# The recurrence's hop as two 64x64 products on the diagonal tiles

**Profile.** One profiled execution on the slowest core, in us unless ns is written; L12 is line 12 of the kernel. 1 busy time (PEld: TensorE's weight loads), 2 busy tenths in 40 slices (PEclk: granted clock), 3 DMA queues, 4 the chain that ended last, 5 costly groups with the idle time before them and its releaser, 6 DMA issues. The chain is left out here.

```text
span 1058.7 us, 43673 instructions; the slowest of 8 cores (1043.2 to 1058.7 us)
## 1 busy us (share of the span) xinstructions
PE 967.5 (91%) x19742; PEld 883.7 (83%) x19742; DVE 578.7 (55%) x1647; ACT 428.5 (40%) x941; POOL 48.2 (5%) x59
## 2 busy tenths in 40 slices
PE   2999988799998999998999998999987977999997
PEld 2899965678887888887888887888876977999997
DVE  4741218268776677776677776777763522111003
ACT  4622324475445445454455554555541121311003
POOL 0000000110000000000000000000000000000000
PEclk9999999999999899998999999999997998999999
DMA  8460321201001001001001001000028058999800
GB/s 224 122 207 1 119 74 40 76 28 41 26 7 63 5 3 66 6 7 63 4 7 64 4 7 64 3 27 5 4 76 299 5 192 257 340 338 343 322 18 22
DMA packets 20881, 94.71 MB, mean 89 GB/s; under 512 B 3260, under 2 KB 12488, under 8 KB 14552
## 3 DMA queue, kind: packets, MB, share of 16 engines
q1 hardware_dynamic: 20696, 91.91, 26.1%
HBM read 90.00 MB, written 1.90 MB: 87 GB/s over the span
## 5 line engine op out<-in xcount | busy, mean ns | idle before, releaser
L114 ACT ACT_TABLE_LOAD x57 | 73.1, 1283 | 21.7 <-PEq L837 11.5
L121 PE MATMUL psum<-h_high,rwkv_w_high_v 128*128 128x384 f32 (+1 forms) x192 | 76.5, 398 | 0.0
L121 PE MATMUL psum<-h_high,rwkv_w_high_k 128*128 128x384 f32 (+1 forms) x192 | 74.9, 390 | 1.7 <-PEq L500 1.7
L1486 PE MATMUL psum<-rwkv_Gs,rwkv_XQ 32*32 32x32 f32 x4352 | 59.6, 196 | 11.0 <-issue 10.5
L1486 PE MATMUL psum<-rwkv_X,x 32*32 32x32 f32 x4352 | 59.0, 195 | 9.3 <-issue 8.4
L1486 PEld LDWEIGHTS psum<-rwkv_Gs,rwkv_XQ 32*32 32x32 f32 x4352 | 48.0, 107 | 19.7 <-issue 11.9
L122 PE MATMUL psum<-h_low,rwkv_w_high_v 128*128 128x384 f32 (+1 forms) x192 | 63.1, 329 | 0.0
L123 PE MATMUL psum<-h_high,rwkv_w_low_v 128*128 128x384 f32 (+1 forms) x192 | 63.0, 328 | 0.0
L123 PE MATMUL psum<-h_high,rwkv_w_low_k 128*128 128x384 f32 (+1 forms) x192 | 61.4, 320 | 0.9 <-issue 0.9
L1486 PEld LDWEIGHTS psum<-rwkv_X,x 32*32 32x32 f32 x4352 | 47.6, 106 | 17.0 <-issue 9.2
L122 PE MATMUL psum<-h_low,rwkv_w_high_k 128*128 128x384 f32 (+1 forms) x192 | 61.1, 318 | 0.0
(11 more groups left out here) (333 smaller groups left out, 2546.6 us busy)
## 6 DMA issues: line engine op xcount, KB each, us to landing
gate_tiles<-in_w_ff SPq DMA_DIRECT2D x8, 2048.0 KB, 26.6
end_ring<-in_w_ff SPq DMA_DIRECT2D x6, 2048.0 KB, 23.4
panel_raw<-in_panels SPq DMA_DIRECT2D x9, 1024.0 KB, 7.3
x<-in_w_kv SPq DMA_DIRECT2D x8, 1024.0 KB, 6.6
gate_tiles<-in_w_gates SPq DMA_DIRECT2D x3, 2048.0 KB, 21.4
x<-in_w_r SPq DMA_DIRECT2D x8, 512.0 KB, 8.3
x<-in_w_ff SPq DMA_DIRECT2D x2, 2048.0 KB, 24.4
gate_tiles<-in_w_mix SPq DMA_DIRECT2D x3, 1280.0 KB, 11.2
```

What stands on the lines that cost most here:

```text
L114: self.nc.scalar.preload_act_table_set(name)
L121: nc.tensor.matmul(out, w_hi, x_hi, start=k == 0, stop=False)
L1486: last = nc.tensor.matmul(out[r, c, :], stationary(r, c, g % 2), moving(r, c), start=True, stop=True)
```

**Starting point.**

| | before |
|---|---|
| median of 3 runs | 1063.92 us (1061.01 to 1069.69) |
| profiled execution: time / span of the slowest core | 1060.48 / 1058.7 us |
| TensorE matmul busy | 967.5 us, 91% of the span, 19742 instructions |
| VectorE / ScalarE / GpSimd busy | 578.7 / 428.5 / 48.2 us |
| first and last hop | 248.1 and 857.2 us from the span's start |
| hops ("a" at L1532, "s" at L1537) | 136 + 136, two matmul records each |

**Task.**

```python
S_t = S_{t-1} diag(w_t) + (S_{t-1} a_t) b_t^T + v_t k_t^T ;  y_t = S_t r_t     # S: 64 x 64, 16 heads, 1024 prompt tokens + 4
```

```python
W   = A^T S + R           # hop "a"
S'  = P * (Z^T W) + SP    # hop "s"
```

**Modification.** Each hop becomes two products of 64x64, one for each head on its own half of the partitions. AB and ZB lose their second block and its zeros; one instruction each writes them, where there were two; GpSimd's memsets and their semaphore go, and four zero halves of the rate weights are written as 0 times the identity.

```diff
-        BB, KK, AB = sb("BB", UC, C), sb("KK", UC, C), [sb(f"AB{b}", UC, 2, C) for b in range(QUNITS)]
+        BB, KK, AB = sb("BB", UC, C), sb("KK", UC, C), [sb(f"AB{b}", UC, C) for b in range(QUNITS)]
...
-        KK_T, KVP, RV, ZB = sb("KT", UC, C), sb("KVP", UC, C), sb("RV", UC, C), sb("ZB", UC, 2, C)
+        KK_T, KVP, RV, ZB = sb("KT", UC, C), sb("KVP", UC, C), sb("RV", UC, C), sb("ZB", UC, C)
...
-                for t in blocked:
-                    nc.gpsimd.memset(t, 0.0).then_inc(zero_blocks, 1)
...
-                    for h in range(2):
-                        act_i.done((f"z{h}", n), nc.scalar.activation(ZB[half[h], 0:chunks_of(n), h, :], ZZ[half[h], 0:chunks_of(n), :], ACT.Copy))
+                    act_i.done(("z", n), nc.scalar.activation(nc_of(ZB, n), nc_of(ZZ, n), ACT.Copy))
...
-                    for h in range(2):
-                        vec_p.done((f"a{h}", v), nc.vector.scalar_tensor_tensor(AB[part(v)][half[h], 0:n, h, :], by_chunk(kn[b], v)[half[h]], -1.0, by_chunk(pp[b], v)[half[h]], ALU.mult, ALU.mult))
+                    vec_p.done(("a", v), nc.vector.scalar_tensor_tensor(AB[part(v)][:, 0:n, :], by_chunk(kn[b], v), -1.0, by_chunk(pp[b], v), ALU.mult, ALU.mult))
...
-                        nc.vector.tensor_copy(rate_w[s][i][1][half[1 - i], :], zeros[half[1 - i], 0:P]).then_inc(zero_rates, 1)
+                        nc.vector.tensor_scalar(rate_w[s][i][1][half[1 - i], :], ident[half[1 - i], :], 0.0, None, ALU.mult).then_inc(zero_rates, 1)
...
-                        last = nc.tensor.matmul(WW, AB[part(u)][:, c, :, :], S[s][:, c, :], start=True, stop=True)
+                        for r in half:
+                            last = nc.tensor.matmul(WW[r], AB[part(u)][r, c, :], S[s][r, c, :], start=True, stop=True)
...
-                        last = nc.tensor.matmul(SS, ZB[:, c, :, :], W[:, c, :], start=True, stop=True)
+                        for r in half:
+                            last = nc.tensor.matmul(SS[r], ZB[r, c, :], W[r, c, :], start=True, stop=True)
```

More of the change, by code:

```diff
@@ L772, in rwkv @@
         vec_w = marks("vec_ahead", [(z, u) for u in units for z in ("scaled_k", "k", *(["r"] if tail(u) else []), "scaled_v", "v")])
-        vec_p = marks("vec_prep", [(n, u) for u in units for n in ["cum", "kmax", "kkn", "a0", "a1", "pk", *(["rkk", "r"] if tail(u) else []), "pb", *(["bon"] if tail(u) else [])]])
+        vec_p = marks("vec_prep", [(n, u) for u in units for n in ["cum", "kmax", "kkn", "a", "pk", *(["rkk", "r"] if tail(u) else []), "pb", *(["bon"] if tail(u) else [])]])
         pool_p = marks("pool_prep", per(["km", "bb"]))
@@ L776, in rwkv @@
         vec_i = marks("vec_inverse", [(n, u) for u in units for n in ["lt", "lk", *(["rb", "rk"] if tail(u) else []), "ltd", "ld", "g0", "x0", "xq0", "g1", "x1", "xq1", *(f"{m}{i}" for i in levels[2:] for m in ("g", "x", "xq")), "xt", "last_t", "kvp"]])
-        act_i = marks("act_inverse", per(["bt", "kt", "v", "last_y", "last_t", "r", "z0", "z1"], ["q"]))
+        act_i = marks("act_inverse", per(["bt", "kt", "v", "last_y", "last_t", "r", "z"], ["q"]))
         pe_c = marks("pe_chain", [k for u in units for k in [*hops(u, HOPS), *([("y", u)] if tail(u) else [])]])
@@ L782, in rwkv @@
         rates_high, rates_low, zero_rates = (sem(n) for n in ("rates_high", "rates_low", "zero_rates"))
-        zero, zero_blocks, r_in, tables_in = (sem(n) for n in ("zero", "zero_blocks", "r_w_in", "lora_w_in"))
+        zero, r_in, tables_in = (sem(n) for n in ("zero", "r_w_in", "lora_w_in"))
         s0_in, stored, prefetched = sem("s0_in"), sem("stored"), sem("shift_stored")
@@ L793, in rwkv @@
         ZEROED = 1 + len(padded) + len(firsts)
-        blocked = [m[:, :, :, :] for m in (*AB, ZB)]
         readers = {"decay": (act_p, "sig_w"), "rate": (act_p, "sig_a"), "ksum": (vec_p, "kmax"), "bonus": (vec_p, "bon"), "centre": (act_o, "sq"), "var": (act_o, "ln"), "gate": (vec_o, "out")}
@@ L972, in squares @@
                     vec_w.wait(act, ("k", v))
-                    after(act, vec_p, "a1", before_it(v))
+                    after(act, vec_p, "a", before_it(v))
                     after(act, pool_p, "bb", before_it(v))
@@ L1301, in _ @@
                 vec.wait_ge(zero, ZEROED)
-                vec.wait_ge(zero_blocks, len(blocked))
-                zeros = blocked[0].rearrange("p c h t -> p (c h t)")
                 for s in range(2):
                     for i in range(2):
-                        nc.vector.tensor_copy(rate_w[s][i][1][half[1 - i], :], zeros[half[1 - i], 0:P]).then_inc(zero_rates, 1)
+                        nc.vector.tensor_scalar(rate_w[s][i][1][half[1 - i], :], ident[half[1 - i], :], 0.0, None, ALU.mult).then_inc(zero_rates, 1)
                 slots({"weights": at_unit(0, begin), "matrix": at_unit(1, chunk_matrix), "own_masks": at_unit(1, own_masks, valid_post), "x0": at_unit(1, level_0), "spread": at_unit(1, spread),
@@ L1393, in decay @@
                         pe.wait_ge(zero, ZEROED)
-                        pe.wait_ge(zero_blocks, len(blocked))
                     side_free(("decay", v))
@@ L1442, in grams @@
                     vec_p.wait(pe, ("bon" if tail(n) else "pb", n))
-                    after(pe, act_i, "q" if valid_post(n - 1) else "z1", n - 1)
+                    after(pe, act_i, "q" if valid_post(n - 1) else "z", n - 1)
                     for c in range(chunks_of(n)):
-                        straight(c, GB, lambda h, r: BB[r, c, :], lambda h, r: AB[part(n)][r, c, h, :])
-                        last = crossed(c, GK, lambda h, r: KK[r, c, :], lambda h, r: AB[part(n)][r, c, h, :])
+                        straight(c, GB, lambda h, r: BB[r, c, :], lambda h, r: AB[part(n)][r, c, :])
+                        last = crossed(c, GK, lambda h, r: KK[r, c, :], lambda h, r: AB[part(n)][r, c, :])
                     if tail(n):
@@ L1531, in hop @@
                             act_c.wait(pe, ("y", u - 1))
-                        last = nc.tensor.matmul(WW, AB[part(u)][:, c, :, :], S[s][:, c, :], start=True, stop=True)
+                        for r in half:
+                            last = nc.tensor.matmul(WW[r], AB[part(u)][r, c, :], S[s][r, c, :], start=True, stop=True)
                     else:
                         if c == 0:
-                            act_i.wait(pe, ("z1", u))
+                            act_i.wait(pe, ("z", u))
                         vec_c.wait(pe, ("a", c, u))
-                        last = nc.tensor.matmul(SS, ZB[:, c, :, :], W[:, c, :], start=True, stop=True)
+                        for r in half:
+                            last = nc.tensor.matmul(SS[r], ZB[r, c, :], W[r, c, :], start=True, stop=True)
                     pe_c.done((HOPS[m], c, u), last)
```

**After the run.** Change in run time: +0.74%.

The changed kernel takes 1071.30 us (median of 21 runs), the kernel before 1063.64 us (21 runs): a ratio of 1.0074, 95% interval 1.0051 to 1.0096, that is 5.4 to 10.2 us slower.

The account below looks back on a forecast made before the run. TensorE was taken to bound the recurrence. Per pair, +1.6, +0.6 and -0.6 us gave +1.6 us, +13 us over 8 pairs, less perhaps 2 us from shorter writes: 1075 us, between 1063 and 1086.

Parts of the forecast that it names:

- TensorE bounds the recurrence: In the recurrence, TensorE is busy 97.58 of 100 us (500 to 600 us), so hops count by their TensorE time.
- The price of a change of tile, 0.09 us: On TensorE, the first 64x64 product after a 384-column product starts after 0.26 us, not 0.17: 0.09 us later.
- a wait of particular products: Way to a faster kernel: the 0.09 us is no tile change; a hop costs 0.21 us against 0.26, about 1050 us.
- A new hop's price of 0.29 to 0.35 us against 0.26: Hop between fill product and 32x32 step: 0.09 tile change, 0.11 to 0.17 passes, about 0.09 after; about 0.06 us more.
- Three hops of a pair's 34 stand between fills: Hops between two fill steps gain two changes of tile, about +0.2 us each, +0.6 us a pair.
- Four hops a pair border on 64x64 steps: Hops beside 64x64 steps lose a change of tile, about -0.15 us each, -0.6 us a pair.
- Shorter writes give back perhaps 2 us of waits: Shorter writes of AB and ZB, off the path on VectorE and ScalarE, give back perhaps 2 us of short waits.
- 27 hops a pair: Of a pair's 34 hops, those between a fill product and a 32x32 step: together +1.6 us a pair.

**Why the prediction was right in its direction, and which terms were off.**

The prediction was 1075 us, between 1063 and 1086; the kernel takes 1071.3 us, 0.74% more than before (0.51 to 0.96%). The main cause of the loss is the change of tile: a hop's two products run in 64x64 tiles, but most hops follow a 128x128 product, and the first product after a change of tile starts 0.09 us later (0.267 us after a 384-column product, 0.177 before the change, medians over eight cores). On one core 255 of the 272 hops follow a 128x128 product. The Trainium skill says in "TensorEngine Tiling (Array Packing)", Key Properties, that a change of the tiling mode drains the engine. The trace agrees in that the first product behind a change starts later, by these 0.09 us. The weights of the hop's first pass were loaded behind the fill product and now begin to load only with the hop itself (0.266 us after the fill product's start in place of 0.003, medians); whether the 0.09 us are the draining or this load that can no longer start ahead, no run separates. With the new hops came a second part of the loss, a lower granted clock, which is told behind the table.

- TensorE bounds the recurrence, so hops count by their time on TensorE: right. After the change it is busy for 94.6 to 98.3 of each 100 us between 300 and 800 us, and kernels in which only the hops differ took other times.
- The price of a change of tile, 0.09 us: right, 0.090 us in the median. It is not a wait of particular products, which was the way named for a faster kernel: with the hops alone changed, and their waits for VectorE as before, the kernel was 1.16% slower (0.82 to 1.49%), and with the same pair of products in only 31 of the hops that border on 64x64 steps it was 0.54% faster (0.27 to 0.82%).
- A new hop's price of 0.29 to 0.35 us against 0.26: too low in its middle. From the end of the fill product's 0.177 us on, it is 0.090 and 0.262 us, 0.352 in all, the upper end, so 0.09 us more and not 0.06. The products gave nothing back on the way to the 32x32 step (0.262 against 0.260 us). In the medians the pair's second pass starts 0.107 us after the first, and the 128x128 hop's 0.055 us after, its first weights loaded behind the fill product; from the last pass to the next step it is then 0.155 us against 0.205. The two differences cancel.
- Three hops of a pair's 34 stand between fills, about +0.2 us each: nearly right. The distance between those neighbours went from 0.32 to 0.53 us after 384 columns (0.19 to 0.22 us more over all widths), but 32 hops of the 272 stand so, and not 24.
- Four hops a pair border on 64x64 steps and gain about 0.15 us: nearly right on the average. After such a step the stretch became mostly 0.21 or 0.37 us shorter, before one about 0.09 us. With 31 such hops changed alone the kernel was 5.4 us faster (2.9 to 8.7), where 0.15 us each makes 4.7.
- Shorter writes give back perhaps 2 us of waits: in proportion the term that was most off. VectorE had two writes of AB in its list ahead of additions that hops wait for, and they were late by up to half a microsecond. With the writes split again TensorE's ways to hops and to 64x64 steps take 7 us longer than with the single writes (90.8 against 83.7 us, mean of eight cores). That is read from traces; the times of those two kernels do not separate them, so its worth in time was not shown.

That the time came near the forecast is in part luck: the price of a hop was 0.03 us too low for 27 hops a pair, some 6 us in all, the return of the shorter writes 5 us too low by the traces, and the two errors pull against each other. The granted clock, for which the forecast had no term, moved too. The outcome, within 1%, had a chance of 0.40, less than the 0.50 for slower by over 1%.

The sum over one core, by the distances from start to start of TensorE between the first and the last hop (mean of eight cores, one execution each; "hops alone" has the two products and the old tensors and writes):

| us | before | the change | hops alone |
|---|---|---|---|
| 128x128 product to hop | 49.6 | 66.1 | 71.2 |
| in the hop, out of it, into it from 64x64, and from 64x64 products that run between a hop's to the 32x32 step | 78.4 | 74.4 | 74.2 |
| 128x128 product to 64x64 step | 21.2 | 17.8 | 19.7 |
| all else | 453.2 | 458.9 | 453.9 |
| first to last hop | 602.4 | 617.2 | 619.0 |
| of it at the lower clock | 38.0 | 55.9 | 53.8 |

254 of the hops behind a 128x128 product lie in that stretch, and at 0.09 us they would be 23 us; the way to them took 16.4 us more. Most of what is missing are idle stretches of over 0.15 us ahead of some of these hops: 4.2 us in the kernel before, 4.4 us with the hops alone changed, none after the change. The way out of the hops gives 4.0 us, the ways to 64x64 steps give 3.4 us, and 9.0 us remain. That is close to the 7.7 us between the medians, but these two executions differ by more, 14.8 us, and the 5.7 us of "all else" belong to it.

Part of it can be the clock. The last row is the time at its lower level, 1.2 GHz, half of the full one: 17.9 us more after the change. If all work takes twice as long there (an estimate, and an upper bound), that makes 9.0 of the 14.8 us, and 7.9 of the 16.6 us with the hops alone changed. It is no chance of one execution: with the hops alone changed the mean granted clock was 0.961 over four executions, in the kernel before, run beside it, 0.967 over fifteen. So the lower clock comes with the new hops and may cost as much as their place on TensorE; why it is lower was not shown. The 0.09 us do not hang on it: over the hops at the full clock alone the medians are 0.177 and 0.267 us too. Nor does the whole loss: 5.8 and 8.7 us remain by this estimate.

**What to carry to other kernels.**

Count changes of tile, not elements: here a smaller product paid only where a neighbour on TensorE had the same tile already, and a lone one between products of another tile was paid for with the change ahead of it, and came with a lower granted clock. So zero blocks that keep a small product in the tile of its surroundings can be the cheaper form. And a shorter write on an engine that is not the bottleneck can still shorten the bottleneck's waits, where that engine has it in line ahead of what the bottleneck waits for.

**What the runs showed of the hardware.**

A 128x128 product in fp32 with 64 columns costs 0.224 us when its weights are loaded in line (the second of two hops), but a single one loads the weights of its first pass behind a long product ahead of it and then has only 0.055 us between its passes. A pair on the diagonal 64x64 tiles costs 0.116 us in line, both halves starting within 0.01 us of each other and writing to the same bank of PSUM, on different partitions. "TensorEngine Tiling (Array Packing)" of the Trainium skill, Theoretical Speedup, gives up to 2 times for a dimension of 64; the trace agrees, with 0.224 over 0.116, 1.9 times, as long as no tile changes.

Doubling the 128x128 hop cost 40 us, though 272 times 0.224 us is 61 us. Part of the rest went into waits that shrank (44.7 us in place of 49.6 from 128x128 products to hops), and the 32x32 steps took 103.9 us in place of 111.3 us of TensorE (mean of eight cores), at a mean granted clock of 0.970 against 0.966; how the two hang together was not tried.
